# A two-layer decoder trunk on eight cores: turned tiles of the MLP and of the gated embedding in other buffers, at other times, and weight sums formed in place

## What was changed

- `x2T` is laid out by tile. The eight tiles of the second half are scaled at the start of `down` and no longer during `up`, seven into `x2T` itself (one place ahead of where each is turned to) and one into a buffer of its own, so that `fbuf` no longer shares with them; evictions wait for the scaling, not for the transposes. The transposes are issued one for every two quarters of a product.
- The gated embedding has a ring of eight turned tiles; the first eight are cast and turned in products 2 to 6 of the last `down`. Its weights load into quadrants of `hidT` that are no longer needed.
- Two of the five weight sums of a block are formed in place, and stored with the two raw quadrants; the load of the next block is issued in the middle of a block's sums, for 8 blocks beside GLA and 8 beside the attention. The bias table is loaded ahead of the sums, and the low-rank weights of the second layer after the first layer's embedding.

The diff, cut to its core:

```diff
...
 NPROD = 7
-WSUM = (0, 1, 5, 2, 3, 4, 6)
-KT_GLA = 9
-RAW_G = ((KT_GLA + 1) // 2, KT_GLA // 2)
-RAW_P = (8 - RAW_G[0], 8 - RAW_G[1])
+WSUM = (4, 5, 0, 1, 6, 2, 3)
...
     fbuf = at("fbuf", [128, 8, D], F32)
-    x2T = at("x2T", [128, 8, 1024], BF16)
+    x2T = at("x2T", [128, 8, 8, 128], BF16)
+
+    def scaled_tile(u):
+
+        if u < 8:
+            return xsM[u][:, :]
+        return xsL[:, :] if u == 15 else x2T[:, u - 7, :, :].rearrange("p a b -> p (a b)")
...
-    hT = at("hT", [128, 4, 8, 128], BF16)
-    xsP = [xs[0], xs[1]] + [at("xsP%d" % j, [128, D], BF16) for j in range(2)]
-    wpp = at("wpp", [128, 2, D], BF16)
-    sgm = at("sgm", [128, 2, 2, 512], F32)
+    hT = at("hT", [128, 8, 8, 128], BF16)
+
+    def wgt(dc, nb):
+
+        return hidT[:, 16 + 8 * nb + dc, 512:1024]
+
+    def wpp(kc, nb):
+
+        return hidT[:, 24 + 2 * nb + kc, 0:512]
+
+    xsW = [nc.alloc_sbuf_tensor_at("xsW%d" % j, [128, D], BF16, offset=wb_base + 4096 + 2048 * j) for j in range(2)]
+
+    def cast_tile(t):
+        if t < 8 or t % 4 > 1:
+            return xs[t % 2][:, :]
+        return xsW[t % 4][:, :]
     pT0 = nc.alloc_sbuf_tensor_at("pT0", [128, 2, 1024], BF16, offset=wb_base)
     cur[0] = base + 84 * 1024
     pT1 = at("pT1", [128, 2, 1024], BF16)
+    sgm = at("sgm", [128, 2, 2, 512], F32)
     pT = (pT0, pT1)
 
...
-                                   [x2T[:, dc, tg * 512:(tg + 1) * 512] for dc in range(8)]).then_inc(p_m1, 1)
+                                   [x2T[:, 4 * tg:4 * tg + 4, dc, :] for dc in range(8)]).then_inc(p_m1, 1)
...
+                            nc.scalar.wait_ge(v_xs, n_xs(l, 15))
                         if hf == 1 and prod == 0 and tt == 0:
                             nc.scalar.wait_ge(v_est, l * 32 + 24)
                         nc.scalar.copy(out=fbuf[:, tt, cs], in_=product_bank(prod, tt)).then_inc(a_fb, 1)
                         nc.scalar.copy(out=fbuf[:, 4 + tt, cs], in_=product_bank(prod, tt)).then_inc(a_fb, 1)
                 if hf == 1:
-                    cast(l, 0)
-                    cast(l, 1)
+                    for t in range(5):
...
+                        cast(l, t)
                     for tt in range(4):
                         nc.scalar.wait_ge(v_acc, adds_of(m, 4, tt))
...
                         if tt % 2 == 1:
                             root(tt // 2, 4 + tt - 1)
-                    cast(l, 2)
-                    cast(l, 3)
+                            cast(l, 5 + tt // 2)
+                    cast(l, 7)
                     for tt in range(4):
                         nc.scalar.wait_ge(v_acc, adds_of(m, 6, tt))
                         square_f(l, 12 + tt, tt)
...
             nc.scalar.wait_ge(v_h, l * 32 + 16 + rest_of(t) + 1)
-            if t >= 4:
-                nc.scalar.wait_ge(d_hT[t % 4], 16 * (l * 4 + t // 4))
+            if t == 8 or t == 9:
+                nc.scalar.wait_ge(p_ch, chunk_of(l * 2 + 1, 6, 1))
+            elif t == 10 or t == 11:
+                nc.scalar.wait_ge(d_hT[t - 4], 16 * (l * 2 + 1))
+            elif t >= 12:
+                nc.scalar.wait_ge(d_hT[t - 12], 16 * (l * 2 + 2))
             elif t >= 2:
-                nc.scalar.wait_ge(p_m2, prod_of(l * 2 + 1, 5, 3))
+                nc.scalar.wait_ge(d_hT[t - 2], 16 * (l * 2 + 1))
             else:
                 nc.scalar.wait_ge(v_hid, (l * 2 + 2) * 64)
                 nc.scalar.wait_ge(p_ch, chunk_of(l * 2 + 1, 2, 2))
-            nc.scalar.copy(out=xsP[t % 4][:, :], in_=h[:, t, :]).then_inc(a_hc, 1)
+            nc.scalar.copy(out=cast_tile(t), in_=h[:, t, :]).then_inc(a_hc, 1)
 
...
-            if u >= 8:
-                nc.vector.wait_ge(d_xT[u % 8], n_xT(l, u - 8))
-            v.scalar_tensor_tensor(out=xsM[u % 8][:, :], in0=h[:, u, :], scalar=ss2[:, u + 2, 1:2], in1=gpre[:, 0, :], op0=ALU.mult,
+            if u == 8:
+                nc.vector.wait_ge(p_m1, (l * 2 + 1) * 64)
+            v.scalar_tensor_tensor(out=scaled_tile(u), in0=h[:, u, :], scalar=ss2[:, u + 2, 1:2], in1=gpre[:, 0, :], op0=ALU.mult,
                                    op1=ALU.mult).then_inc(v_xs, 1)
...
-                        scaled_mlp(l, 8 + fb)
-                    else:
+                    if hf == 1:
...
             def down(hf):
                 m = l * 2 + hf
+                if hf == 0:
+                    for u in range(8, 16):
+                        scaled_mlp(l, u)
                 hidden_sum(hf, "cd", 0)
                 hidden_sum(hf, "cd", 1)
...
                 nc.gpsimd.wait_ge(p_proj, l * 32)
                 nc.gpsimd.wait_ge(v_ple, l * 32)
+                low_rank(l)
                 nc.gpsimd.memset(Vst[:, :, :].rearrange("p t (i o e) -> p (t i) o e", o=3, e=64)[:, :, 1, :], 1.0).then_inc(o_one, 1)
 
         def weight_quadrants(l, kt, tiles):
 
             src = w2_d[l].rearrange("(a k p) c -> p a k c", a=2, p=128)[:, :, kt, :]
             if kt >= 2 and kt != KT_GLA and kt != KT_GLA + 1:
-                nc.gpsimd.wait_ge(o_ws, l * 80 + 5 * (kt - 1))
                 if kt < KT_GLA:
-                    nc.gpsimd.wait_ge(d_raw[kt % 2], 16 * (l * RAW_G[kt % 2] + kt // 2))
+                    nc.gpsimd.wait_ge(d_quad[kt % 2], 64 * l + 16 * (kt // 2))
                 else:
-                    nc.gpsimd.wait_ge(d_rawP[kt % 2], 16 * (l * RAW_P[kt % 2] + kt // 2 - RAW_G[kt % 2]))
+                    nc.gpsimd.wait_ge(d_quadP[kt % 2], 64 * l + 16 * (kt // 2 - 4))
             dma(out=tiles[kt % 2][:, :, :].rearrange("p (a b) c -> p a (b c)", a=2), in_=src).then_inc(d_wq[kt % 2], 16)
 
-        def weight_sums(l, kt, q, out):
-
+        def weight_sums(l, kt, tiles, out, load_ahead):
+
+            q = tiles[kt % 2]
             gp = nc.gpsimd.tensor_tensor
-            k = l * 16 + kt
+            k = l * 80 + 5 * kt
             nc.gpsimd.wait_ge(d_wq[kt % 2], 16 * (l * 8 + kt // 2 + 1))
             if 0 < kt < KT_GLA:
-                nc.gpsimd.wait_ge(d_sumA, 16 * (l * KT_GLA + kt))
+                nc.gpsimd.wait_ge(d_sum, 128 * l + 16 * kt)
             elif kt > KT_GLA:
-                nc.gpsimd.wait_ge(d_sumP, 16 * (l * (16 - KT_GLA) + kt - KT_GLA))
+                nc.gpsimd.wait_ge(d_sumP, 128 * l + 16 * (kt - KT_GLA))
             gp(out=out[:, 0, :], in0=q[:, 1, :], in1=q[:, 3, :], op=ALU.subtract).then_inc(o_ws, 1)
             gp(out=out[:, 1, :], in0=q[:, 2, :], in1=q[:, 0, :], op=ALU.subtract).then_inc(o_ws, 1)
-            gp(out=out[:, 2, :], in0=q[:, 0, :], in1=q[:, 1, :], op=ALU.add).then_inc(o_ws, 1)
-            if 0 < kt < KT_GLA:
-                nc.gpsimd.wait_ge(d_sumB, 16 * (l * KT_GLA + kt))
-            gp(out=out[:, 3, :], in0=q[:, 0, :], in1=q[:, 3, :], op=ALU.add).then_inc(o_ws, 1)
-            gp(out=out[:, 4, :], in0=q[:, 2, :], in1=q[:, 3, :], op=ALU.add).then_inc(o_ws, 1)
-            nc.gpsimd.wait_ge(o_ws, 5 * (k + 1))
+            gp(out=out[:, 2, :], in0=q[:, 0, :], in1=q[:, 3, :], op=ALU.add).then_inc(o_ws, 1)
+            if load_ahead:
+                weight_quadrants(l, kt + 1, tiles)
+            gp(out=q[:, 1, :], in0=q[:, 0, :], in1=q[:, 1, :], op=ALU.add).then_inc(o_ws, 1)
+            gp(out=q[:, 2, :], in0=q[:, 2, :], in1=q[:, 3, :], op=ALU.add).then_inc(o_ws, 1)
...
             nc.gpsimd.memset(qgz[0:64, :, 1, :], 0.0).then_inc(o_zero, 1)
-            nc.gpsimd.wait_ge(p_v, 16 * (l + 1))
-            dma(out=wbV[:, :, :], in_=cols(w_in_d[l], 1024, 512)).then_inc(d_wV, 16)
-
...
                 nc.gpsimd.wait_ge(d_hs, 256 * l)
             weight_quadrants(l, 0, wqG)
+            nc.gpsimd.wait_ge(p_v, 16 * (l + 1))
+            dma(out=wbV[:, :, :], in_=cols(w_in_d[l], 1024, 512)).then_inc(d_wV, 16)
             weight_quadrants(l, 1, wqG)
+            dma(out=biasM[:, :, :, :, :], in_=bias_d.rearrange("p (k r a q) -> p k r a q", k=5, r=4, a=2)).then_inc(d_bias, 16)
             nc.gpsimd.wait_ge(o_zero, 2 * (l + 1))
             for kt in range(KT_GLA):
-                weight_sums(l, kt, wqG[kt % 2], wsG)
-                if kt + 2 < KT_GLA:
-                    weight_quadrants(l, kt + 2, wqG)
-            nc.gpsimd.wait_ge(d_raw[0], 16 * RAW_G[0] * (l + 1))
-            nc.gpsimd.wait_ge(d_raw[1], 16 * RAW_G[1] * (l + 1))
-            nc.gpsimd.wait_ge(d_sumA, 16 * KT_GLA * (l + 1))
-            nc.gpsimd.wait_ge(d_sumB, 16 * KT_GLA * (l + 1))
-            dma(out=biasM[:, :, :, :, :], in_=bias_d.rearrange("p (k r a q) -> p k r a q", k=5, r=4, a=2)).then_inc(d_bias, 16)
+                weight_sums(l, kt, wqG, wsG, 1 <= kt < KT_GLA - 1)
 
             nc.gpsimd.wait_ge(p_gv, (l + 1) * 16)
...
             for kt in range(KT_GLA, 16):
-                nc.gpsimd.wait_ge(d_wq[kt % 2], 16 * (l * 8 + kt // 2 + 1))
-                dma(out=w2s_d[l, 5:7, :, kt, :].rearrange("m p c -> p m c"), in_=wqA[kt % 2][:, 0:4:3, :]).then_inc(d_rawP[kt % 2], 16)
-                weight_sums(l, kt, wqA[kt % 2], wsA)
```

(121 more changed lines are left out.)

11 lines of the change are left out of this document (2 added, 9 removed).

## The program it belongs to

```python
for i in range(DEPTH):                                   # 2 layers
    xn = rmsnorm(h, pre_mix_g[i])
    proj = xn @ w_in[i]                                  # 1024 x 3088
    ...                                                  # gla_branch, dilated_branch
    mix = jnp.concatenate([o_gla, o_dil], axis=-1).astype(h.dtype) @ w_out[i]
    h = h + rmsnorm(mix, post_mix_g[i])
    xn = rmsnorm(h, pre_mlp_g[i])
    f = jnp.square(jax.nn.relu(xn @ w_mlp_in[i])) @ w_mlp_out[i]   # 1024 -> 4096 -> 1024
    h = h + rmsnorm(f, post_mlp_g[i])
    h = h + jax.nn.sigmoid(h @ w_ple_gate[i]) * (p[i] @ w_ple_proj[i])
```

## Where the time went without the edit

| | before |
|---|---|
| measured, 3 runs | median 1844.87 us (1838.4 to 1848.74) |
| profiled execution, its own time | 1838.42 us |
| span of its slowest core | 1837.4 us (all cores: 1794.9 to 1837.4) |
| mean granted TensorE clock of that core | 0.971 |
| TensorE matmul (PE) busy | 1694.2 us (92%) |
| VectorE (DVE) busy | 1079.5 us (59%) |
| ScalarE (ACT) busy | 838.8 us (46%) |
| GpSimd (POOL) busy | 374.5 us (20%) |
| chain that ended last: TensorE / DMA / GpSimd | 72% / 12% / 4% |

### Profiler output for the unedited kernel

How to read it: one execution, slowest core, us unless ns; L and a number is a source line. 1 busy time by engine, 2 the same in 40 slices (tenths; PEclk the granted TensorE clock), 3 DMA queues, 4 the chain that set the end, 5 groups by cost and what they waited for, 6 DMA issues and landing times.

```text
span 1837.4 us, 33470 instructions; the slowest of 8 cores (1794.9 to 1837.4 us)
## 1 busy us (share of the span) xinstructions
PE 1694.2 (92%) x11568; PEld 836.8 (46%) x11568; DVE 1079.5 (59%) x1405; ACT 838.8 (46%) x1416; POOL 374.5 (20%) x418
## 2 busy tenths in 40 slices
PE   4997999899986989999899979998999889999998
PEld 2443566544432434444344445665444334444443
DVE  4666766695432545556686657777945253553776
ACT  6455766764411024313553566677644110443143
POOL 3282255000010100121123722740000111001100
PEclk9998999999997999999899989999999999999999
DMA  8986575874576456467998856758555945445666
GB/s 231 172 185 120 119 176 148 135 199 67 83 120 109 138 72 90 97 182 157 189 217 183 183 118 151 172 133 213 116 73 78 134 144 127 69 69 157 186 139 196
DMA packets 253362, 259.39 MB, mean 141 GB/s; under 512 B 142928, under 2 KB 212560, under 8 KB 252944
## 3 DMA queue, kind: packets, MB, share of 16 engines
q0 software_dynamic: 84912, 148.88, 42.2%
q1 hardware_dynamic: 168288, 108.37, 23.9%
HBM read 261.11 MB, written 52.43 MB: 171 GB/s over the span
## 4 chain that ended last, share of the span: by engine, by line
PE 72%; DMA 12%; POOL 4%; issue 4%; SPq 3%; DVE 3%; ACT 2%; DVEq 0%; ACTq 0%; POOLq 0%
PE pp L441 33%; PE pp L868 17%; PE pp L803 6%; PE pp L678 4%; PE pp L763 3%; SPq L1829 3%; DMA wqG<-w_mlp_out 2%; DMA x2T<-xsM 2%; DMA w_sums<-wsG 2%; DMA wbA<-w_in 2%; PE pp L702 2%; PE pp L724 2%; PE pp L640 1%; DMA wbA<-w_mlp_in 1%; DMA wbV<-w_in 1%
## 5 line engine op out<-in xcount | busy, mean ns | idle before, releaser
L868 PE MATMUL pp<-wd,hidT 128*128 128x512 bf16 x1536 | 337.0, 382 | 14.8 <-DMA wd<-w_sums 14.6
L1170 ACT ACTIVATE sqr<-pp 128x512 f32<-128x512 f32 x256 | 152.8, 597 | 382.9 <-PE pp L441 352.2
L1536 DVE SCALAR_TENSOR_TENSOR hidT<-pp,sqr 128x512 bf16<-128x512 f32 x256 | 175.3, 690 | 205.2 <-ACT sqr L1170 204.9
L868 PEld LDWEIGHTS pp<-wd,hidT 128*128 128x128 bf16 x1536 | 150.7, 98 | 199.7 <-issue 22.0
L441 PE MATMUL pp<-x2T,wbA 128*128 128x512 bf16 x1024 | 228.0, 384 | 8.7 <-DMA wbA<-w_mlp_in 8.7
L441 PE MATMUL pp<-x2T,wbB 128*128 128x512 bf16 x1024 | 223.6, 379 | 0.0
L1087 ACT ACTIVATE ebf<-pp 128x1024 bf16<-128x1024 f32 (+1 forms) x152 | 145.9, 1008 | 76.2 <-PE pp L724 75.0
L441 PEld LDWEIGHTS pp<-x2T,wbA 128*128 128x128 bf16 x1024 | 101.1, 99 | 133.3 <-issue 15.6
L441 PEld LDWEIGHTS pp<-x2T,wbB 128*128 128x128 bf16 x1024 | 100.2, 98 | 120.8
L1791 POOL DMA_DIRECT2D wd<-w_sums x112 | 59.5, 532 | 423.9 <-PE pp L868 321.3
L1577 DVE TENSOR_TENSOR fbuf<-fbuf,pp 128x512 f32<-128x512 f32 x128 | 78.8, 680 | 82.7 <-PE pp L868 82.7
(11 more groups left out here) (168 smaller groups left out, 2643.2 us busy)
## 6 DMA issues: line engine op xcount, KB each, us to landing
wd<-w_sums POOLq DMA_DIRECT2D x112, 512.0 KB, 4.3
h<-x SPq DMA_DIRECT2D x32, 512.0 KB, 12.8
wbA<-w_mlp_in POOLq DMA_DIRECT2D x16, 1024.0 KB, 9.7
wbB<-w_mlp_in POOLq DMA_DIRECT2D x16, 1024.0 KB, 10.1
Vn<-v_natural SPq DMA_DIRECT2D x16, 768.0 KB, 7.8
wqG<-w_mlp_out POOLq DMA_DIRECT2D x18, 512.0 KB, 7.7
w_sums<-wsA POOLq DMA_DIRECT2D x14, 640.0 KB, 5.4
h_between<-h SPq DMA_DIRECT2D x16, 512.0 KB, 5.3
```

The costliest lines, as they stand in the source:

```text
L868: ins = nc.tensor.matmul(product_bank(prod, tt), lhsT=hidden(prod, 4 * j + kc, tt), rhs=wd[j][:, kc, :], start=(j == 0 and kc == 0), stop= ...
L1170: act_(out=sqr[:, q % 2, :], in_=bank(HB[q % 4]), func=AF.Square).then_inc(a_hsq, 1)
L1536: v.scalar_tensor_tensor(out=hidT[:, fb * 4 + q // 2, (q % 2) * 512:(q % 2 + 1) * 512], in0=bank(HB[q % 4]), scalar=0.0, in1=sqr[:, q % 2, ...
```

## Timing with the edit

Change in run time: +0.63%.

The changed kernel takes 1857.89 us (median of 9 runs) beside 1845.4 us for the kernel before in the same runs; the ratio is 1.0063, with a 95% interval of 1.0035 to 1.0091. It is slower by some 0.6%, where 2.3% faster had been forecast. One of the nine runs took 2032.95 us, with the four cores of one die at a granted clock of 0.84 to 0.85; such runs, which most of the other kernels have too, count in the medians and not in the ratios.

A forecast was written before the change was run, and what follows sets the result against it. TensorE, busy 92% of the span, was taken as the bound, so only its stalls could be won: 23.6 + 10 + 8.3 + 3 = 45 us, less 5 for new waits, plus 3 from the clock: 1845 - 43 = 1802 us, range 1780 to 1832.

The forecast's parts named there:

- the sums' term, "take off 3 us": Attention's first projection (line 640): of TensorE's 17.5 us wait there, 3 us were to go.
- The longer period of a block: Weight sums beside GLA: a block takes 11 us instead of 7.8, adding about 20 us over six of eight blocks.
- One block fewer beside GLA: 8 us: Weight sums beside GLA: one block fewer returns 8 us against the longer period.
- An earlier start: Weight sums beside GLA: starting earlier returns "some" time against the longer period, no size given.
- The bias table's 10.3 us: Loads ahead of the gate weights: the bias table no longer lands before them, 10.3 us returned.
- its ways to be slower: Sums' longer period, 20 us a layer, plus `wd` loads delayed in every product: 1860 us; chance of slower 0.06.
- A steadier clock: TensorE's clock: 3 us back from running more steadily.
- 23.6 us for the evictions: First `down` of each layer: product 2's wait for product 0's eviction, held by eight transposes, goes; 23.6 us in all.
- 10 us for `wd`: Loads of `wd` in the burst of transposes: pacing spreads the burst and saves 10 of 14.6 us.
- the eight scalings on VectorE are hidden behind product 0: First `down`: the eviction waits only for eight VectorE scalings, which should end while product 0 runs; part of the 23.6 us.
- the gated embedding, counted as 8.3 us won: Gated embedding: the 8.3 us wait for `hT` goes, as eight tiles are turned by the end of the products.
- 5 us for all new waits together: Where transposes and the embedding's weights meet the loads of products: some 5 us of new waits, counted against the gains.

## Afterwards

### Why the prediction was wrong

**The main cause: the weight sums beside GLA, with one load ahead, end 18 us later, and TensorE waits for what stands behind them.** With the weight sums alone put back, the kernel took 1809.05 us, 1.9% faster than the kernel before; with them it is 0.6% slower (1857.89 us). That is 2.6%, or 47 us, over two layers; the interval reaches from 2.0 to 3.1%. The load of the next block is now issued after three of a block's five sums, so most of its landing lies open. GpSimd's timeline of the changed kernel (start us, us; in brackets the idle time before):

```profile
142.06 1.15 POOL L1734 TENSOR_TENSOR wsG<-wqG 128x512 bf16<-128x512 bf16 x1 [5.17 <-DMA wqG<-w_mlp_out]
...
145.38 0.72 POOL L1722 DMA_DIRECT2D wqG<-w_mlp_out  x1
146.12 1.17 POOL L1739 TENSOR_TENSOR wqG<-wqG 128x512 bf16<-128x512 bf16 x1
147.24 1.16 POOL L1740 TENSOR_TENSOR wqG<-wqG 128x512 bf16<-128x512 bf16 x1
153.64 1.15 POOL L1734 TENSOR_TENSOR wsG<-wqG 128x512 bf16<-128x512 bf16 x1 [5.25 <-DMA wqG<-w_mlp_out]
...
170.55 0.91 POOL L1770 DMA_DIRECT2D wbA<-w_in  x1
```

A block takes 153.64 - 142.06 = 11.6 us, of which 5.2 are idle until the load has landed; before it took 7.8 us. The attention's weights are asked for at 170.6 us, and before at 152.3. A kernel that differs from the changed one only by a third buffer, so that loads run two ahead, had blocks of 8.0 us, asked for those weights at 145.7 us and took 1812.15 us, a ratio of 0.984. That shows the cause: not the sums in place, not their stores, but that only one load is in flight. An earlier issue of the load with two buffers was not tried. A buffer is taken up by 5.6 us of sums, the store of its quadrants (3.7 to 6.4 us) and 8.1 us of the next load, which for two buffers makes 9 to 10 us a block at best; this is an estimate from the changed kernel's trace. The Trainium skill asks to "Double-buffer for performance" so that DMA overlaps compute ("Trainium Kernel Development and Optimization", Best Practices). The runs agree with the aim. Two buffers were enough while the raw quadrants could be stored as soon as they had landed, with blocks of 7.8 us; for sums in place, whose store comes after them, two gave 11.6 us and three 8.0.

**The step that failed: the sums' term, "take off 3 us".** The prediction counted the new sums as a gain of 3 us on the wait at the attention's first projection; they measured a loss of 47 us. The longer period of a block was forecast nearly right: 11 us against 11.6, and against 12.0 as the mean from the second block to the last (93.0 to 165.0 us), which adds 25 us to a layer and not 20. The prediction then paid this back with three credits:

- One block fewer beside GLA: 8 us. It came as counted, with 7.8 us a block before.
- An earlier start. The first sum did start earlier (71.6 us and not 80.2), but the second block started at 93.0 us and not at 88.1: the store of the first block's sums comes behind the store of the values and then behind the loads of `wbV` and the bias table, now issued ahead of it. The chain of waits of the changed kernel between 60 and 182 us shows both:

```profile
65.95 9.66 DMA v_natural<-Vst
75.74 17.11 DMA w_sums<-wsG
...
96.30 8.86 DMA wqG<-w_mlp_out
```

  With the bias table loaded behind the sums (and the buffers in another place), that store landed in 9.1 us instead of 17.1.
- The bias table's 10.3 us off the landing of the gate weights. This went unused: TensorE has no wait for the gate weights any more, as what ends last is ScalarE's work behind the sums.

Together the sums end some 18 us later in a layer. The prediction had this among its ways to be slower (the longer period in full ahead of the gate weights, and a delayed `wd` load in every product: 1860 us) and gave slower a chance of 0.06. Of the two halves only the first came true; with the turned tiles alone changed, TensorE had no wait for `wd` at all. That the time comes near 1860 us is in part luck.

**The missed wait.** One of the new quadrant buffers and the sums' own buffer lie on the bytes of gates 12 to 15, so ScalarE may not write gate 12 before every sum is stored. ScalarE's waits between 60 and 240 us in the changed kernel:

```profile
ACT sil L1026 <- DMA w_sums<-wqG: 27.7, 1, 27.7
```

ScalarE stands for 27.7 us, and all that it owes TensorE in the GLA outputs stands behind that: 22.7 us of idle TensorE in this layer and 22.6 in the next. That wait is part of the change (its four lines stand in the full diff, not in the cut one), and the prediction did not have it. It explains where TensorE stops but not how long: with the buffers elsewhere and that wait gone, TensorE waited 40.8 us at the attention's first projection instead, and the kernel took 1844.38 us, a ratio of 1.0029, only 0.3% below the changed kernel's. The loads behind the sums cast f32 to bf16, which by the Trainium skill only GpSimd's DMAs do ("DMA: Bandwidth & Descriptors", SWDGE vs HWDGE vs iDMA), so they stay in that program; in these traces every such load is issued there.

**The clock was counted the wrong way round.** A steadier clock was to give 3 us back. In the first `down` it is steadier: 1.00 from 547 to 637 us, where the kernel before had 0.77 in its idle stretch from 545 to 576. But the new idle time has its own price, and the mean of the slowest core is 0.967, beside 0.971 before. With the turned tiles alone changed the credit was right in kind: the medians of both dies were 0.983, beside 0.977 and 0.976 before. Busy time and granted clock of stretches in the changed kernel (us, PE busy, PEld, DVE, ACT, POOL, PEclk, DMA share, GB/s):

```profile
150.00:172.00 22.00, 3.90 (x41) 2.22 (x38) 3.11 (x9) 0.00 (x0) 13.26 (x13) 0.67 0.52 130
172.00:182.00 10.00, 4.49 (x16) 2.20 (x17) 2.61 (x5) 6.99 (x14) 0.35 (x1) 0.52 0.97 127
182.00:200.00 18.00, 16.68 (x128) 9.05 (x128) 13.65 (x28) 15.62 (x33) 0.00 (x0) 1.00 0.45 69
```

While TensorE is busy for only 3.9 of 22 us, the granted clock is 0.67 of 2.4 GHz on average, then 0.52 over the next 10 us, which is the level of 1.2 GHz for most of that time; it is back at 1.00 afterwards, with TensorE busy for 16.7 of 18 us. The Trainium skill says the same: "the default state is throttled, and activity releases the throttle" ("TensorE: Matmul & The Clock Gate", What's actually happening).

**Where the prediction was right: the first `down`.** It took off 23.6 us for the evictions and 10 us for `wd`. The products of the first `down` now run without a break in both layers, and that part alone took the kernel to 1806.31 us, a ratio of 0.9784, which is 40 us (the interval reaches from 1.1 to 3.2%). That the eight scalings on VectorE are hidden behind product 0 holds. In the changed kernel, though, 11.3 of the 14.6 us behind `wd` are left, all of them in the last `down` of a layer. They come mostly with the embedding's part: there were none with the turned tiles alone, 3.1 us with the turned tiles and the new sums, 8.4 us with the turned tiles and the embedding's part, and 11.3 us with all three.

**Also wrong: the gated embedding, counted as 8.3 us won.** In the first layer the wait for `hT` fell to 4.8 us, but `xnT` took 8.1 us in the same stage, against 0.6 before. The DMA engines were full there in both kernels (a share of 1.1 before); that an earlier `hT` doesn't change what they have to move is the likely reason, but it was not tested. Stretches of that stage in the changed kernel:

```profile
890.00:925.00 35.00, 35.00 (x164) 15.85 (x163) 24.29 (x38) 27.23 (x47) 2.63 (x3) 1.00 1.25 164
925.00:957.00 32.00, 19.57 (x74) 7.30 (x72) 18.58 (x23) 10.51 (x19) 11.75 (x9) 0.84 1.25 245
```

In the last `down` the gate weights now come in two loads of 1,024 by 512 beside transposes. TensorE's waits there, between 1675 and 1860 us, where the kernel before had none:

```profile
PE pp L883 <- DMA wd<-w_sums: 6.4, 2, 4.0
```

With this part alone undone the kernel took 1841.73 us, a ratio of 1.0009, 0.5% below the changed kernel's. Without the late sums the same part made a difference of 0.2%, within the intervals. The traces are clearer than the times. Medians over the eight cores of each kernel, in us, each counted from the first matmul of the last `down`:

| | last `down` of layer 1 to the next layer's first projection | last `down` of layer 2 to the end |
|---|---|---|
| before | 179.1 | 172.3 |
| turned tiles of the MLP alone | 180.8 | 171.5 |
| changed, embedding's part as before | 181.4 | 171.7 |
| changed, sums as before | 181.4 | 179.8 |
| changed, third buffer | 183.0 | 180.9 |
| changed | 181.7 | 180.0 |

Single cores lie between 173 and 193 us in the first column. In the second they lie between 171.2 and 173.3 us without the part but for one at 179.2, and between 173.3 and 185.4 us with it. So the part shows no gain in the first layer and costs 8 us from the last `down` on, with late sums and without. The prediction had 5 us for all new waits together. What in it costs the time, its transposes or its weight loads, stays open, as they were not tried apart.

### What to carry to other kernels

When sums are formed in place to save a buffer, count the buffers in time, not in bytes: each is held from the issue of its load to the landing of its store, and that store can only start after the sums. Divide this time by the number of buffers and compare it with the period that is needed. Then follow the program order of the engine that does the side work: its end, here of sums that nothing nearby reads, is what the next stage's loads wait for. And look in a diff for each wait that newly joins two engines; it tells where a delay may show, and taking it away tells whether it is the cause.

### What the runs showed of the hardware

In the stage of the gated embedding, where the DMA engines are full (a share of 1.1 to 1.25), earlier transposes shortened nothing: from the last `down` to the next layer's first projection the median over the cores was 179.1 us before and 181.7 us after, and the wait changed its name, from `hT` to `xnT`. And a store of 384 KB took 17.1 us to land with three casting loads (1,024, 512 and 1,280 KB) issued 8 to 10 us before it, and 9.1 us in the kernel with the largest of them moved away and the buffers in another place, beside a median of 3.5 us for all these stores of the changed kernel.
